# Recurrence scores of six levels made in 32-token blocks and stacked in 32 columns per head

### What does this kernel compute?

```python
def hgrn2_direction(q, k, v, logf):
    mask = jnp.tril(jnp.ones((HG_CHUNK, HG_CHUNK), dtype=jnp.float32))
    def step(state, inp):
        qc, kc, vc, gc = inp
        b = jnp.cumsum(gc, axis=2)
        o_inter = jnp.einsum('bhtk,bhkv->bhtv', qc * jnp.exp(b), state)
        diff = b[:, :, :, None, :] - b[:, :, None, :, :]
        decay = jnp.exp(jnp.minimum(diff, 0.0)) * mask[:, :, None]
        scores = jnp.einsum('bhtk,bhsk,bhtsk->bhts', qc, kc, decay)
        o_intra = jnp.einsum('bhts,bhsv->bhtv', scores, vc)
        ...
    ...
# o = o_fwd + o_bwd, normalised per head, times silu of a gate
```

### What does the change do?

For levels 0 to 5 each 128 x 128 product is replaced by four products of 32 tokens with 32 tokens; block j writes to partitions 32j to 32j+31 of the bank, and each head takes 32 of its columns. VectorE's masked copy then covers 32 columns per head, into the part of `at` that holds the scores across groups later. The masks of these levels are packed in the same way. After level 5 ScalarE spreads the blocks in `at` to the diagonal, in eight copies per half, and level 6's copy and the copy of the scores across groups wait for that. Levels 6 and 7 stay as they were.

```diff
@@ TensorE, levels(half, name)
                         for hd in range(HH):
-                            mm = pe.matmul(tp[k % BANKS][:, hd * P:(hd + 1) * P], sk[:, hd, s * P:(s + 1) * P],
-                                           sq[:, hd, s * P:(s + 1) * P], start=True, stop=True)
+                            if lv >= NEAR_LEVELS:
+                                mm = pe.matmul(tp[k % BANKS][:, hd * P:(hd + 1) * P], sk[:, hd, s * P:(s + 1) * P],
+                                               sq[:, hd, s * P:(s + 1) * P], start=True, stop=True)
+                                continue
+                            for j in range(P // NEAR):
+                                a = s * P + j * NEAR
+                                mm = pe.matmul(tp[k % BANKS][j * NEAR:(j + 1) * NEAR, hd * NEAR:(hd + 1) * NEAR],
+                                               sk[:, hd, a:a + NEAR], sq[:, hd, a:a + NEAR], start=True, stop=True)
                         mm.then_inc(tp_done, 1)
@@ ScalarE
             def across(half):
+                act.wait_ge(near_spread, 2 * half + 2)
...
+            def spread_near(half):
+                act.wait_ge(sem("p_copied"), 16 * half + 2 * NEAR_LEVELS)
+                for s in range(2):
+                    for j in range(P // NEAR):
+                        rows = slice(j * NEAR, (j + 1) * NEAR)
+                        ins = sc.activation(at[rows, s, :, s * P + j * NEAR:s * P + (j + 1) * NEAR],
+                                            at[rows, s, :, (1 - s) * P:(1 - s) * P + NEAR], ACT.Copy)
+                    ins.then_inc(near_spread, 1)
@@ ScalarE, gated_chunks
                     if lv < 7:
                         stage_level(half, lv + 1)
+                    if lv == NEAR_LEVELS - 1:
+                        spread_near(half)
@@ VectorE, take_scores(half, lv)
+                    if lv < NEAR_LEVELS:
+                        v.copy_predicated(at[:, s, :, (1 - s) * P:(1 - s) * P + NEAR],
+                                          msk[:, lv:lv + 1, 0:NEAR].to_broadcast([P, HH, NEAR]),
+                                          tp[k % BANKS][:, 0:HH * NEAR].rearrange("p (a b) -> p a b", a=HH)
+                                          ).then_inc(sem("p_copied"), 1)
+                        continue
+                    if lv == NEAR_LEVELS:
+                        dve.wait_ge(near_spread, 2 * half + s + 1)
                     v.copy_predicated(at[:, s, :, s * P:(s + 1) * P], ...
@@ VectorE, once at the start
-            link(v.tensor_copy(msk[:], mskf[:]))
+            for j in range(P // NEAR):
+                rows = slice(j * NEAR, (j + 1) * NEAR)
+                link(v.tensor_copy(msk[rows, 0:NEAR_LEVELS, 0:NEAR], mskf[rows, 0:NEAR_LEVELS, rows]))
+            link(v.tensor_copy(msk[:, NEAR_LEVELS:, :], mskf[:, NEAR_LEVELS:, :]))
```

More of the change, by code:

```diff
@@ L24 @@
 P = 128
+NEAR = 32
+NEAR_LEVELS = 6
 S = 256
@@ L340, in program @@
         hg_tot = sem("hg_tot")
+        near_spread = sem("near_spread")
         pv_sq = sem("pv_sq")
```

### What did one profiled run look like?

How to read it: one execution, slowest core, us unless ns; L and a number is a source line. 1 busy time by engine, 2 the same in 40 slices (tenths; PEclk the granted TensorE clock), 3 DMA queues, 4 the chain that set the end, 5 groups by cost and what they waited for, 6 DMA issues and landing times.

```text
span 1125.9 us, 14013 instructions
## 1 busy us (share of the span) xinstructions
PE 1116.6 (99%) x5786; PEld 955.9 (85%) x5786; DVE 852.4 (76%) x991; ACT 546.8 (49%) x559; POOL 32.0 (3%) x53
## 2 busy tenths in 40 slices
PE   9999999999999999999999999999999999999997
PEld 8998998888888888887888888889988888888886
DVE  7899879977776768578677677479967866767675
ACT  6756456634754443356644343453332535444431
POOL 1000000000100000000000000000001000000000
PEclk9999999999999999999999999999999999999999
DMA  8864554448567777543477868557853654876761
GB/s 293 305 249 150 195 185 145 150 180 313 190 231 289 278 286 284 208 162 141 159 269 272 306 240 324 205 210 287 299 211 112 255 231 168 317 299 244 302 239 38
DMA packets 37967, 259.56 MB, mean 231 GB/s; under 512 B 4240, under 2 KB 4752, under 8 KB 7440
## 3 DMA queue, kind: packets, MB, share of 16 engines
q1 hardware_dynamic: 36144, 251.78, 60.3%
q0 software_dynamic: 1616, 6.82, 1.7%
q10 hardware_dynamic: 144, 0.07, 0.0%
HBM read 257.60 MB, written 1.05 MB: 230 GB/s over the span
## 4 chain that ended last, share of the span: by engine, by line
PE 97%; DVE 1%; issue 1%; ACT 0%; POOL 0%; POOLq 0%; DVEq 0%; ACTq 0%
PE pair L505 28%; PE pair L498 20%; PE pair L570 11%; PE pair L588 10%; PE pair L535 5%; PE pair L531 5%; PE pair L637 4%; PE tp L685 3%; PE tp L774 3%; PE pair L608 2%; PE tp L1078 1%; PE tp L801 1%; PE tp L1054 1%; PE tp L981 1%; PE pair L901 1%
## 5 line engine op out<-in xcount | busy, mean ns | idle before, releaser
L1567 DVE TENSOR_TENSOR w_lo<-raw,w_hi 128x2048 fp32r<-128x2048 f32 x179 | 407.4, 2289 | 76.3 <-ACT w_hi L1105 75.2
L1105 ACT ACTIVATE w_hi<-raw 128x2048 fp32r<-128x2048 f32 x180 | 344.2, 1918 | 229.8 <-DMA raw<-stream 136.1
L505 PE MATMUL pair<-w_hi,ht_lo 128*128 128x512 f32 x456 | 178.1, 391 | 0.0
L505 PE MATMUL pair<-w_lo,ht_hi 128*128 128x512 f32 x456 | 177.7, 390 | 0.0
L505 PE MATMUL pair<-w_hi,ht_hi 128*128 128x512 f32 x456 | 177.5, 389 | 0.0
L1576 DVE SCALAR_TENSOR_TENSOR raw<-raw,crow 128x1024 f32<-128x1024 f32 x112 | 132.4, 1220 | 1.3 <-DMA raw<-stream 1.2
L505 PEld LDWEIGHTS pair<-w_hi,ht_lo 128*128 128x128 f32 x456 | 85.6, 188 | 18.6 <-DVE w_lo L1567 0.4
L505 PEld LDWEIGHTS pair<-w_lo,ht_hi 128*128 128x128 f32 x456 | 85.6, 188 | 18.0
L505 PEld LDWEIGHTS pair<-w_hi,ht_hi 128*128 128x128 f32 x456 | 85.6, 188 | 17.4
L498 PE MATMUL pair<-w_hi,ht_lo 128*128 128x512 f32 x328 | 90.9, 399 | 0.0
L498 PE MATMUL pair<-w_hi,ht_hi 128*128 128x512 f32 x328 | 87.7, 389 | 0.0
(11 more groups left out here) (361 smaller groups left out, 1821.0 us busy)
## 6 DMA issues: line engine op xcount, KB each, us to landing
raw<-stream SPq DMA_DIRECT2D x236, 1024.0 KB, 4.9
raw<-stream SPq DMA_DIRECT2D x8, 256.0 KB, 6.2
xres<-x SPq DMA_DIRECT2D x2, 512.0 KB, 4.7
prow<-rows POOLq DMA_DIRECT2D x1, 1024.0 KB, 9.1
xres<-x POOLq DMA_DIRECT2D x2, 512.0 KB, 5.2
dt<-decay POOLq DMA_DIRECT2D x1, 1024.0 KB, 8.8
sgw<-sg_wT POOLq DMA_DIRECT2D x1, 512.0 KB, 5.7
lnrow<-rows POOLq DMA_DIRECT2D x2, 256.0 KB, 7.3
```

The source lines that it names most:

```text
L505: mm = pe.matmul(pair[use % 2][:, t, :], a[:, 4 * c + k, t * P:(t + 1) * P], b[:, w % WS, k * 512:(k + 1) * 512], start=(c == 0 and k == 0 ...
L1105: sc.activation(w_hi[:, w % WS, :], raw[:, n % RAW, :], ACT.Copy).then_inc(hi_done, 1)
L1567: v.tensor_tensor(w_lo[:, w % WS, :], raw[:, n % RAW, :], whi32[:, w % WS, :], ALU.subtract).then_inc(raw_done, 1)
```

### What were the times without the change?

| | |
|---|---|
| time, median of three | 1127.93 us |
| the profiled execution: its own time, and its span | 1127.87 us, 1125.9 us |
| TensorE (PE) busy | 1116.6 us, 99% of the span |
| VectorE (DVE) busy | 852.4 us, 76% |
| ScalarE (ACT) busy | 546.8 us, 49% |
| chain that ended last | PE 97%, of which the level products (L774) 3% |
| granted TensorE clock | 0.999 |

### Faster or slower?

Change in run time: -0.88%.

The change makes the kernel faster: 1117.97 us (median of four runs, 1117.70 to 1118.49) against 1127.95 us for the kernel before on the same chip, 9.98 us less. The ratio is 0.9912, with a 95% interval from 0.9895 to 0.9929. The profiled execution's span is 1115.6 us, against 1125.9 us; the granted clock is 0.998.

A forecast was written before the change was run, and what follows sets the result against it. The prediction took TensorE as the pace setter: 45 ns a narrow record made a block 2.9 us, 1.2 us more, times twelve 14 us, so 1142 us, slower. The range was 1117 to 1165 us.

The forecast's parts named there:

- TensorE sets the pace of these levels: In the changed stretch, TensorE's chain from weight chunk to level products to next chunk runs without a gap.
- A narrow record costs 45 ns, so the block grows from 1.70 to 2.9 us: In twelve blocks of level products, 64 narrow records at 45 ns each add 1.2 us a block, 14 us in all.
- two bounds: Narrow product record on TensorE: 27 ns if only columns cost, block 1.70 us; 106 ns if unchanged, block 6.8 us.
- What was read into the weight loads: TensorE's loads, 190 ns for 128 columns and 282 ns for 97: a narrower load is not shorter, four times as many.
- The strongest way to the other side: Level products on different 32-column strips overlap, halving twelve blocks of 1.70 us: 10 us saved, 1118 us; chance one in five.
- VectorE's copies free an engine that sets nothing: VectorE's 24 masked copies, some 0.45 us less each, free about 11 us, but nothing on TensorE's chain waits for them.
- ScalarE's small copies fit in its idle time: ScalarE's eight small copies per half were claimed to fit in its idle time.

### Why was the prediction wrong?

The main cause of the gain is that the four narrow products of a head, which use four different 32-column strips of TensorE's array, overlap. One level's block of products, 64 narrow records for sixteen wide ones, took 0.69 us in place of 1.70 us. The same records in an order that puts eight in a row on one strip take 1.44 us, and the kernel then takes 1127.05 us, with 9.1 of the 10.0 us given back. That order also changes which addresses follow each other, and it does not tell overlapping weight loads from overlapping multiplications; no run separates these. The prediction was 1142 us, slower; 1117.97 us was measured, just above the lower end of its range, 1117 to 1165 us.

**TensorE sets the pace of these levels.** Right for the kernel before: with the narrow copies alone and the wide products kept, the kernel took 1128.51 us against 1127.89 us, and its chain ran through TensorE without a gap.

**A narrow record costs 45 ns, so the block grows from 1.70 to 2.9 us.** This is the step that failed. A record cost 10.8 ns and the block shrank to 0.69 us. The estimate was put between two bounds, 27 ns for the columns and 106 ns for an unchanged record, and the truth lay under both. Even with one strip after the other it was too high: a record then costs 22.5 ns, half of the estimate and less even than the 27 ns of the lower bound. What was read into the weight loads led it astray. A load of 97 columns that lasts 282 ns beside 190 ns for 128 was taken to say that a narrow load is not shorter; one of 32 columns takes 109 ns. The two loads differ in more than their width: the code takes every ninth element (`ROW // 32`) for the 97 columns, and neighbouring elements for the 128 and for the 32. And the length of a record was taken as a sign of its cost, though the trace showed wide loads of 190 ns in a stretch with one record every 106 ns.

**The strongest way to the other side: the strips overlap, 1118 us.** The mechanism was right, but it was given one chance in five. That the time came out so exactly is in part luck. It stood for half of 1.70 us saved in each of twelve blocks, 10 us; by the starts, 1.01 us was saved on the products and 0.11 us lost around them per level, and about 0.8 us more was lost in other places (below). With two strips by turns the block took 0.87 us and the kernel 1120.67 us, between one strip and four. The Trainium skill, "TensorEngine Tiling (Array Packing)", section "Key Properties", says that different tiles work in parallel and that a change of tiling mode drains the engine. The runs agree on the first, with a factor of 2.1 between one strip and four. They fit the second: the first narrow product starts 0.32 us after the last wide one, whose pitch is 0.23 us, but no run took the switch away by itself.

**VectorE's copies free an engine that sets nothing.** Right only as long as TensorE is the slower one. Before, VectorE was busy 28.4 of 28.9 us over four levels, so it stood just behind TensorE (stretch, us, then busy us of PE, PEld, DVE, ACT and POOL, the TensorE clock, DMA):

```profile
80.66:109.60 28.94, 28.94 (x161) 25.17 (x160) 28.41 (x39) 19.65 (x23) 0.00 (x0) 1.00 0.44 151
```

With the narrow products alone the kernel took 1121.82 us. In one level VectorE's row of work took 7.19 us, longer than the 6.34 us that a level of the changed kernel takes; ScalarE's staging came late by it, and TensorE waited 0.79 us. In the level before it waited 1.46 us, and over all twelve levels 4.1 us. The narrow copies, 298 ns for 730 ns, shorten the row by 0.86 us a level and are worth 3.9 us, but only together with the quick products; by themselves they are worth nothing. A step off the chain was judged by the chain of before, which the change itself replaced.

**ScalarE's small copies fit in its idle time.** On TensorE's chain nothing shows against it. They take 307 ns each, eight in a row 2.54 us per half, and with full-width products and all of these copies the profiled span was 1125.9 us, as before. The time was still 0.6 us longer at the median (its interval covers no difference, but every run lies above every run of before), most of it outside the span: time less span is 1.9 to 2.0 us in every run of the kernel before and of the narrow products alone, and 2.3 to 2.6 us in every run of the kernels with the packed masks, narrow copies and spreading. Which of these costs the 0.5 us was not tried.

That also accounts for most of what is missing from the sum. By the chain of waits a level became 0.90 us shorter, 10.8 us for twelve, and 10.0 us came out. The profiled span shrank by 10.3 us: in that execution the first block's chain starts 0.39 us later than before, for a reason not shown, and the first two levels take 12.83 us in place of twice 6.34 us. The time outside the span takes back 0.5 us more, which leaves 9.8 us, or the 1118.15 us that this execution took; the runs go from 1117.70 to 1118.49 us.

### What carries over to other kernels?

Where small products stand on TensorE's path, lay them out so that neighbours in the order fall on different 32-column strips, and put the strips in the innermost loop: here the order alone was worth 9 us. Ahead of a change that makes the pacing engine faster, add up what the next engine does in the same stretch: here it was busy for 28.4 of 28.9 us, and until its own work was cut too, 3.9 of the 10.0 us stayed out of reach. Price a pipelined instruction by the pitch of its starts, never by the length of its record.

### What did the runs show of the hardware?

The following had not been expected. Float32 records of 32 columns came every 22.5 ns on one strip, 13.6 ns with two strips by turns and 10.8 ns with four, so that four strips gave a factor of 2.1, not 4. Part of that lies at the block's end: in each of the three orders the next wide product starts 0.13 us after the last narrow one, and this is counted in the block. Between the first and the last start alone the block takes 1.32, 0.75 and 0.57 us, a factor of 2.3; what sets the last figure was not tried. Weight loads of neighbouring columns were 109 ns long with 32 columns and 187 to 192 ns with 128 in these products; the 97 columns taken from every ninth element needed 256 to 282 ns, and whether the step makes them longer was not tried. Going from wide to narrow products and back cost about 0.19 us a level: the first narrow product starts 0.09 us later than another wide one would, and the first wide one after the block 0.13 us behind the last record, where it was 0.03 us before.
